# Layer 1's seven-product MLP stage reordered, its input at 64 and its input sums at 0 bytes modulo 256 in SBUF

## The diff under test

The programs of ScalarE and VectorE in the seven-product stage are put in another order. At its opening the weight splits and the four input sums alternate; two weight sums are made earlier, inside the norm; the squaring and splitting of the plain quad's outputs is moved into the first quad of seven products. Outputs before squaring go to an array `av` of their own, in place of `scr[0]`, `scr[1]`, `sqb` and `acc`; `vsb` now is `scr[0]`. The sum of the second and fourth block is written over the raw slot of the second, not into `wsum[0]`, and the blocks of a quad arrive in another order (third and fourth exchanged). Two spacers of 192 bytes move `h3` from 192 to 64 and `ah` from 192 to 0 bytes modulo 256. TensorE's program is the same.

```diff
...
-B11, B12, B21, B22 = range(4)
+B11, B12, B22, B21 = range(4)
...
         a1 = [sb(n, [P, HALF, T], F32R, mlp1) for n in ("a1hi", "a1lo")]
-        sb("spacer6", [P, 16], F32, mlp1)
+        sb("spacer6", [P, 48], F32, mlp1)
         h3 = [sb(n, [P, KT, T], F32R, mlp1) for n in ("h3hi", "h3lo")]
+        sb("spacer7", [P, 48], F32, mlp1)
         ah = [sb(n, [P, 4, KT // 2, T // 2], F32R, mlp1) for n in ("ahhi", "ahlo")]
         wsum = [sb(f"wsum{i}", [P, D], F32, mlp1) for i in range(2)]
-        vsb = sb("vsb", [P, T], F32, mlp1)
         dsh = sb("dsh", [P, KT // 2], F32, mlp1)
+        vsb = scr[0]
         mlp1.close()
...
         sb("above1", [P, 8 * T], F32, early1)
         a32 = sb("a32", [P, 4, KT // 2, T // 2], F32, early1)
         early1.close()
+        values1 = ExitStack()
+        sb("below2", [P, 48 + HALF * T], F32, values1)
+        av = sb("av", [P, HALF, T], F32, values1)
+        values1.close()
...
+        def outputs(t, tl, pos):
+            n_tile, th = ((0, 0), (1, 1), (1, 0), (0, 1))[pos]
+            return t[:, 4 * tl + n_tile:4 * tl + n_tile + 3:2, part(th)]
...
-                used = [(t_rdy, 4 * i + 1), (t_rdy, 4 * i + 3), (t_rdy, 4 * i + 4), (w_lo, item(q - 1, 5) + 1)]
-                for j in range(4):
-                    sp.wait_ge(*used[j])
+                summed = {B11: 1, B12: 3, B22: 3, B21: 4}
+                lowered = {B11: 0, B12: 4, B22: 5, B21: 3}
+                for j in (B11, B12, B21, B22):
+                    sp.wait_ge(t_rdy, 4 * i + summed[j])
+                    sp.wait_ge(w_lo, item(q - 1, lowered[j]) + 1)
                     weight(q, j)
...
-                    at, t = {1: (1, 0), 2: (2, 1), 4: (3, 0), 6: (4, 1)}[s]
+                    at, t = {1: (1, wsum[0][:, :]), 2: (2, wsum[1][:, :]), 4: (3, raw[:, B12, :]), 6: (4, wsum[1][:, :])}[s]
                     act.wait_ge(t_rdy, 4 * i + at)
-                    S.activation(whi[:, n % 4, :], wsum[t][:, :], ACT.Copy).then_inc(w_hi, 1)
+                    S.activation(whi[:, n % 4, :], t, ACT.Copy).then_inc(w_hi, 1)
...
+                def split_ff(n, value, high):
                     act.wait_ge(ff_r, n + 1)
-                    S.activation(t[:, :], t[:, :], ACT.Square).then_inc(ff_sq, 1)
-                def upper_ff(n0, tl, pos):
-                    n_tile, th = ((0, 0), (1, 1), (1, 0), (0, 1))[pos]
-                    act.wait_ge(ff_sq, n0 + pos + 1)
-                    S.activation(a[0][:, 4 * tl + n_tile:4 * tl + n_tile + 3:2, part(th)], pairs(out_of[pos][:, :]),
-                                 ACT.Copy).then_inc(ff_hi, 1)
-                def plain(quad):
-                    for j in range(4):
-                        n = 32 * layer + j
-                        act.wait_ge(pe_blk, item(quad, j) + 1)
-                        if layer or j >= 2:
-                            act.wait_ge(ff_lo, n - 1)
-                        S.activation(scr[j % 2][:, :], ps[j][:, :], ACT.Relu).then_inc(ff_r, 1)
-                        hi_behind(quad, j)
-                        squared(n, scr[j % 2])
-                        act.wait_ge(ff_sq, n + 1)
-                        S.activation(tile(a[0], j), scr[j % 2][:, :], ACT.Copy).then_inc(ff_hi, 1)
+                    S.activation(value, value, ACT.Square).then_inc(ff_sq, 1)
+                    act.wait_ge(ff_sq, n + 1)
+                    S.activation(high, value, ACT.Copy).then_inc(ff_hi, 1)
...
+                def input_high(m):
+                    act.wait_ge(ah_32, m + 1)
+                    S.activation(ah[0][:, m, :, :], a32[:, m, :, :], ACT.Copy).then_inc(ah_hi, 1)
+                def plain_evict(quad, j):
+                    act.wait_ge(pe_blk, item(quad, j) + 1)
+                    S.activation(tile(av, j), ps[j][:, :], ACT.Relu).then_inc(ff_r, 1)
...
                     late = tl > 0 and seven(quad - 1)
+                    opening = tl > 0 and not late
                     act.wait_ge(pe_blk, item(quad, 0) + 1)
+                    if opening:
+                        act.wait_ge(ff_r, 32 * layer + 4)
                     S.activation(ps[y_][:, :], ps[x_][:, :], ACT.Copy, scale=-1.0).then_inc(y_seed, 1)
+                    if opening:
+                        input_high(2)
                     hi_behind(quad, 0)
                     if late:
-                        upper_ff(n0 - 4, tl - 1, 2)
-                        evict(quad - 1, n0 - 4, 3)
+                        evict(quad - 1, tl - 1, n0 - 4, 3)
+                        squared(tl - 1, n0 - 4, 3)
+                    if opening:
+                        plain_squared(0)
                     act.wait_ge(pe_blk, item(quad, 1) + 1)
                     if i:
                         act.wait_ge(w_out_sb, i)
                     S.activation(vsb[:, :], ps[v_][:, :], ACT.Copy).then_inc(v_out, 1)
                     hi_behind(quad, 1)
-                    if late:
-                        squared(n0 - 1, acc)
-                        upper_ff(n0 - 4, tl - 1, 3)
+                    if opening:
+                        plain_squared(1)
+                        input_high(3)
                     hi_behind(quad, 2)
+                    if opening:
+                        plain_squared(2)
+                        plain_squared(3)
                     hi_behind(quad, 3)
-                    evict(quad, n0, 0)
-                    squared(n0, scr[0])
+                    evict(quad, tl, n0, 0)
+                    squared(tl, n0, 0)
                     hi_behind(quad, 4)
-                    upper_ff(n0, tl, 0)
+                    evict(quad, tl, n0, 1)
+                    squared(tl, n0, 1)
                     hi_behind(quad, 5)
-                    evict(quad, n0, 1)
-                    squared(n0 + 1, scr[1])
-                    evict(quad, n0, 2)
+                    evict(quad, tl, n0, 2)
+                    squared(tl, n0, 2)
                     hi_behind(quad, 6)
-                    upper_ff(n0, tl, 1)
-                    squared(n0 + 2, sqb)
                     if not seven(quad + 1):
-                        upper_ff(n0, tl, 2)
-                        evict(quad, n0, 3)
-                        squared(n0 + 3, acc)
-                        upper_ff(n0, tl, 3)
-                for s in range(4):
-                    act.wait_ge(ah_32, s + 1)
-                    S.activation(ah[0][:, s, :, :], a32[:, s, :, :], ACT.Copy).then_inc(ah_hi, 1)
-                plain(base)
+                        evict(quad, tl, n0, 3)
+                        squared(tl, n0, 3)
+                hi_behind(base, 0)
+                input_high(0)
+                plain_evict(base, 0)
+                hi_behind(base, 1)
+                input_high(1)
+                plain_evict(base, 1)
+                hi_behind(base, 2)
+                plain_evict(base, 2)
+                hi_behind(base, 3)
+                plain_evict(base, 3)
                 for half in range(2):
                     for tl in range(1 - half, 4):
+                        if half == 0 and tl == 2:
+                            act.wait_ge(ah_lo, 4)
...
-                of = (raw[:, B11, :], wsum[0][:, :], wsum[1][:, :], raw[:, B21, :], wsum[0][:, :], raw[:, B22, :],
+                of = (raw[:, B11, :], wsum[0][:, :], wsum[1][:, :], raw[:, B21, :], raw[:, B12, :], raw[:, B22, :],
                       wsum[1][:, :])[s]
                 dve.wait_ge(w_hi, n + 1)
                 V.tensor_tensor(wlo[:, n % 4, :], of, whi[:, n % 4, :].bitcast(F32), ALU.subtract).then_inc(w_lo, 1)
...
                     dve.wait_ge(t_rdy, 4 * i + 1)
                     ins = V.tensor_tensor(wsum[1][:, :], wsum[0][:, :], raw[:, B22, :], ALU.add)
                 elif m == 3:
-                    ins = V.tensor_tensor(wsum[0][:, :], raw[:, B12, :], raw[:, B22, :], ALU.add)
+                    ins = V.tensor_tensor(raw[:, B12, :], raw[:, B12, :], raw[:, B22, :], ALU.add)
...
+                    if kept(n):
+                        weight_sum(q0 + 3, 1)
+                        weight_sum(q0 + 3, 2)
...
                     late, on = tl > 0 and seven(quad - 1), seven(quad + 1)
-                    if late:
-                        lower_ff(n0 - 4, tl - 1, 2)
+                    opening = tl > 0 and not late
                     lower_behind(quad, 0)
-                    weight_sum(quad, 4)
-                    lower_behind(quad, 1)
-                    if late:
-                        lower_ff(n0 - 4, tl - 1, 3)
-                    dve.wait_ge(pe_blk, item(quad, 2) + 1)
-                    dve.wait_ge(v_out, i + 1)
-                    V.tensor_tensor(ps[v_][:, :], ps[y_][:, :], vsb[:, :], ALU.add).then_inc(z_seed, 1)
-                    lower_behind(quad, 2)
-                    lower_behind(quad, 3)
-                    if on:
+                    if opening:
+                        dve.wait_ge(pe_blk, item(quad, 2) + 1)
+                        dve.wait_ge(v_out, i + 1)
```

(157 more changed lines are left out.)

## What the kernel has to compute

```python
def sqrelu_mlp(h, w1, w2):
    a = jax.nn.relu(h @ w1)
    return (a * a) @ w2
...
        h = modulate(x, norm2_w[i], sh2, sc2)
        x = x + g2[:, None, :] * sqrelu_mlp(h, mlp_w1[i], mlp_w2[i])
```

## The kernel as it stood

| | before |
|---|---|
| time, median of 3 | 1368.43 us |
| time of the profiled execution | 1368.77 us |
| its span on the core | 1367.0 us |
| TensorE (matmul) busy | 1337.8 us, 98% of the span |
| VectorE busy | 831.9 us, 61% |
| ScalarE busy | 556.7 us, 41% |
| mean granted TensorE clock | 0.994 |

### Its profile

The page is one execution under the profiler, slowest core; times in us unless marked ns, Lnnn a source line. Parts: engine busy times, 40 slices in busy tenths (PEclk is TensorE's granted clock), DMA queues, the critical chain, the costliest instruction groups (busy, mean ns, idle before and its releaser), DMA issues.

```text
span 1367.0 us, 22617 instructions
## 1 busy us (share of the span) xinstructions
PE 1337.8 (98%) x8566; PEld 1186.3 (87%) x8566; DVE 831.9 (61%) x1482; ACT 556.7 (41%) x866; POOL 172.2 (13%) x220
## 2 busy tenths in 40 slices
PE   7999999999999999999999999999997999999997
PEld 6889898989988888888899898987797988899887
DVE  6785666656775556663366667666668832478333
ACT  5624241414533113432236454535446732267321
POOL 7351515241100000000001101010020000000000
PEclk9999999999999999999999999999998999999999
DMA  9363434313465556552214232322222333233311
GB/s 368 143 217 123 139 116 145 120 53 94 144 219 175 184 184 234 195 186 92 93 63 156 63 93 68 103 63 72 69 63 78 107 112 105 65 105 122 110 62 62
DMA packets 47506, 169.58 MB, mean 124 GB/s; under 512 B 5168, under 2 KB 7344, under 8 KB 46912
## 3 DMA queue, kind: packets, MB, share of 16 engines
q1 hardware_dynamic: 46816, 164.21, 36.3%
q10 hardware_dynamic: 608, 4.23, 0.9%
HBM read 166.29 MB, written 2.13 MB: 123 GB/s over the span
## 4 chain that ended last, share of the span: by engine, by line
PE 87%; DVE 7%; ACT 3%; issue 3%; POOL 0%; DMA 0%; ACTq 0%; DVEq 0%; POOLq 0%
PE bank L1038 20%; PE bank L1040 20%; PE bank L1039 20%; PE bank L1156 4%; PE bank L1157 4%; PE bank L1158 4%; PE bank L1235 2%; PE bank L1495 2%; PE bank L1465 2%; DVE wlo L1657 1%; PE bank L1479 1%; PE bank L1254 1%; PE bank L1224 1%; ACT whi L480 1%; ACT whi L476 1%
## 5 line engine op out<-in xcount | busy, mean ns | idle before, releaser
L463 ACT ACTIVATE whi<-raw 128x1024 fp32r<-128x1024 f32 x176 | 185.6, 1055 | 248.7 <-PE bank L1040 230.8
L1649 DVE TENSOR_TENSOR wlo<-raw,whi 128x1024 fp32r<-128x1024 f32 x177 | 219.2, 1252 | 11.1 <-ACT whi L463 11.1
L962 POOL TENSOR_TENSOR rst<-ssq,mhalf 128x8 f32<-128x8 f32 (+2 forms) x29 | 42.8, 1485 | 1066.9 <-DVE ssq L1593 892.1
L1038 PE MATMUL bank<-a1hi,whi 128*128 128x512 f32 (+1 forms) x288 | 105.7, 367 | 0.3
L1038 PE MATMUL bank<-h1hi,whi 128*128 128x512 f32 (+1 forms) x288 | 105.5, 366 | 0.0
L1038 PE MATMUL bank<-a0hi,whi 128*128 128x512 f32 (+1 forms) x288 | 105.4, 366 | 0.0
L1040 PE MATMUL bank<-a1hi,wlo 128*128 128x512 f32 (+1 forms) x288 | 105.3, 366 | 0.0
L1039 PE MATMUL bank<-a1lo,whi 128*128 128x512 f32 (+1 forms) x288 | 105.3, 365 | 0.0
L1039 PE MATMUL bank<-h1lo,whi 128*128 128x512 f32 (+1 forms) x288 | 105.3, 365 | 0.0
L1039 PE MATMUL bank<-a0lo,whi 128*128 128x512 f32 (+1 forms) x288 | 105.2, 365 | 0.0
L1040 PE MATMUL bank<-a0hi,wlo 128*128 128x512 f32 (+1 forms) x288 | 105.2, 365 | 0.0
(11 more groups left out here) (313 smaller groups left out, 3559.0 us busy)
## 6 DMA issues: line engine op xcount, KB each, us to landing
raw<-stream SPq DMA_DIRECT2D x208, 512.0 KB, 4.2
mring<-mod_rows SPq DMA_DIRECT2D x80, 512.0 KB, 3.7
modf<-mod_rows SPq DMA_DIRECT2D x16, 512.0 KB, 15.2
fb<-negf ACTq DMA_DIRECT2D x4, 1024.0 KB, 6.3
x<-x_t SPq DMA_DIRECT2D x4, 512.0 KB, 5.8
out_t<-x SPq DMA_DIRECT2D x8, 256.0 KB, 2.2
wf<-w_forget SPq DMA_DIRECT2D x1, 512.0 KB, 4.6
par<-params SPq DMA_DIRECT2D x1, 86.0 KB, 2.0
```

Source lines behind the costliest of these rows:

```text
L463: S.activation(whi[:, slot_of(quad, j, more), :], raw[:, j, :], ACT.Copy).then_inc(w_hi, 1)
L962: G.tensor_tensor(rst[:, at:at + n], ssq[:, at:at + n], mhalf[:, 0:n], ALU.pow).then_inc(done, 1)
L1038: PE.matmul(out, wh, hh[0], start=first, stop=False, skip_group_check=shared)
L1649: V.tensor_tensor(wlo[:, w, :], raw[:, j, :], whi[:, w, :].bitcast(F32), ALU.subtract).then_inc(w_lo, 1)
```

## Measured

| | before | after |
|---|---|---|
| time, median | 1368.6 us (4 runs, 1366.8 to 1369.26) | 1358.99 us (4 runs, 1358.33 to 1359.15) |
| span of the profiled execution | 1367.0 us | 1357.4 us |
| VectorE / ScalarE busy | 831.9 / 556.7 us | 831.1 / 559.6 us |
| mean granted TensorE clock | 0.994 | 0.996 |

What follows compares the result with a forecast made beforehand. The prediction took TensorE to set the end nearly alone in layer 1's MLP. Waits 7 us plus clock 3.5 less new waiting 1.5 made 9 us off 1368.4, hence 1359.5 us, range 1354.5 to 1366.

Steps and rivals of the forecast that it cites:

- Main cause: Opening of layer 1's seven-product stage: TensorE's waiting can go, by alternating weights and input sums and putting seeds before squaring.
- Waits: Opening of the seven-product stage: 7 of 9.2 us of TensorE's waiting to go, against 1.5 us of new waiting.
- the four of these, 2.0 us: Opening of the seven-product stage: TensorE waits 2.0 us in four waits for VectorE's seed of the second bank.
- The new waits: First quad of products: third and fourth input sums, their lows and four plain lows on busy VectorE add 1.5 us.
- The 2.3 us wait for a negated seed: Opening of the seven-product stage: TensorE waits 2.3 us for ScalarE's negated seed, part of the 9.2 us.
- Clock: Two windows holding the waits, at clock 0.83 and 0.91: some 3.5 us of clock loss should go with them.
- Addresses: New addresses of h3 and its sums in the seven-product stage: counted as nothing.
- the reason given: Why h3's new address counts as nothing: h3 at the old one streams without gaps already.
- The way to the slower side: Offsets 64 and 0 or shared buffers slow 1,368 matmuls by 8 ns each, 11 us, ending at 1371; slower 0.06.
- the sum of 9: Whole kernel: 7 us of waits plus 3.5 us of clock less 1.5 us of new waiting, 9 us off 1368.4.

## Afterwards

### Why the prediction was right, and where its terms were off

The prediction said 1359.5 us and 9 us of gain; measured were 1358.99 and 9.6. Its cause held. Of its terms, one wait counted as removed only moved, the clock was put 1.4 us too high, and one wait was overlooked.

**Main cause, as predicted: TensorE no longer waits for queues of VectorE and ScalarE at the opening of the seven-product stage.** The stage opens behind the plain quad, the four weight blocks that are multiplied as they are. Before the change VectorE made four input sums and their four low halves (4.63 us for the lows alone) ahead of the first product's low weights, and TensorE waited 4.9 us for these. The reordering alone, at the old addresses, took 1359.93 us against 1368.07, 8.1 us of the gain. With only the inputs' sums and halves put ahead of the weights again, in otherwise the changed kernel, the wait came back with 5.2 us and the granted clock was 0.83 again in that window: 1364.46 us, 5.5 us more than the changed kernel. ScalarE's queue was the second fault behind that: with the first product's weight split alone moved forward in the kernel before, TensorE waited 4.5 us in two waits for ScalarE to empty the banks of the plain quad, and the one run took 1366.24 us, which is not told from the fastest runs of the kernel before (1366.26).

**Waits: expected 7 us gone less 1.5 us of new ones, 5.5 net; measured about 6.1 of these, and 0.7 of another.** By the gaps between starts of matmuls, in excess of the usual spacing, waits of 9.1 us in and ahead of the first three quads became 4.2 us (4.9 gone), and 1.2 us in the last four quads became none. The last part was in the trace, as short waits for VectorE's seed of a bank (a sum written into PSUM that a later product adds to). The prediction put the four of these, 2.0 us, at the opening; they stood at 1071, 1091, 1219 and 1259 us, in the second and third quad and in the second half. The new waits were put on VectorE's fuller queue in the first quad; what was measured there is 0.5 us, and the larger ones are in the second quad: 2.2 us for the negated seed on ScalarE (a finished bank copied with its sign changed) and 1.1 us for VectorE's seed. The 2.3 us wait for a negated seed was thus not removed, as the prediction had it; it was moved one quad on. Its cause (ScalarE emptying, squaring and splitting while it waits for VectorE's weight sums) is read from the two queues and was not tested. Not in the prediction at all were two gaps of 0.37 us, 5 us into the second matrix's matmuls of each half, where TensorE needed the low half of the last output (VectorE finished it at 1105.4 us; the next matmul began at 1105.65). They stand in each trace with the old order of evictions and in none with the new one; no run tested them apart.

**Clock: expected 3.5 us, measured 2.1.** Before, two products ran behind waits with their matmuls 202.6 and 187.0 ns apart on average in place of 117.8: (84.8 + 69.2) x 23 = 3.5 us, so the size of the loss was right. That all of it would go was wrong: behind the wait that moved one product ran at 178.7 in place of 118.7 ns, 1.4 us.

**Addresses: expected nothing; 0.9 us against the new order at the old addresses, about nothing against the kernel before.** TensorE streams two operands in this stage, its input h3 and sums of blocks of it. Moving h3 to 64 and its sums to 0 bytes modulo 256 changed the spacing of matmuls of 256 columns from 117.8 ns to 113.0 to 114.8 on h3 and 118.7 on the sums. Alone they took the kernel before from 1368.07 to 1367.41 us, which its interval (0.9988 to 1.0007) does not tell from nothing; on top of the reordering, from 1359.93 to 1358.99, where the intervals of the two ratios overlap and the spacings carry the reading. Against the kernel before the gain is hidden: ten of its 49 products (24 matmuls each) ran at 113.5 ns at the old addresses, behind waits that the new order removed, 1.1 us less than at 117.8; at the new ones all 49 together take 0.9 us less. That is from one profiled execution of each. That nothing came of the addresses in sum was thus luck. The step that failed was the reason given, that h3 streamed without gaps already: without a wait is not at the best rate. The way to the slower side that was named, 8 ns for each of 1,368 matmuls, was several times too large: the worst pair of addresses tried, both at 0, cost 2.8 us over the changed kernel, 2 ns for each.

So the sum of 9 was near since its errors offset each other: 1.4 us too much for the clock, against 0.6 too little for the waits that were listed, 0.7 for the one that was not, and 0.6 us by which the plain quad began earlier, outside the stage. In the two profiled executions these terms make 6.1 + 0.7 + 2.1 + 0.6 = 9.5 of the 9.6 us. The 0.6 us is no larger than executions of one kernel differ (the kernel before: 1366.8 to 1369.26).

### What to carry to other kernels

Where one engine is the bottleneck and still waits at the seam of two stages, list what stands ahead of the awaited instruction in its engine's queue and ask which of it is needed later; then look at the next engine's queue, since the second fault is hidden by the first. Count a wait as removed only if its new place has been worked out; one that only moves can keep its cost in clock, as here. For an operand that TensorE streams hundreds of times, compare starts per matmul at two or three addresses modulo 256: it is a change of one spacer, and here the worst pair tried was 2.8 us of 1359 behind the best. Look at how many products run at each level, too: at one address there can be two.

### What the hardware showed that I had not expected

- The rate of back-to-back fp32r matmuls of 256 columns, at full granted clock and without waits, took several levels: 113.0 to 113.5, 117.8, 118.7 and 120.0 ns. An operand at 0 bytes modulo 256 ran at 118.7 or 120.0. With both operands at 64 both 113 and 117.8 were seen, each for whole quads; with both at 192 mostly 117.8, but ten products of the kernel before ran at 113.5, and there the level changed at waits of 0.2 to 0.8 us. The Trainium skill, "TensorE: Matmul & The Clock Gate", section "Back-to-back issue gap", gives N / 2.4 + 2.5 ns for an isolated gap, by which 256 columns would be an estimated 109.2 ns; no stretch here reached it, and the measurement decides. The same section says that in a stream with weight loads both operations set the spacing; of TensorE's operands these runs changed only the address of the streamed one, so whether the weight load takes part is not shown.
- A wait does not always cost clock. With the order of the change and both addresses at 192, TensorE waited 2.1 us at nearly the same place, and the window kept its clock at 1.00; with the addresses of the change, a wait of 2.2 us was followed by 0.93. This is from single profiled executions, one of each kernel, so the addresses are not shown to be the reason: the mean granted clock was 0.996, 0.998, 0.998 and 0.996 in the four runs of the changed kernel alone. The window with both addresses at 192:

```profile
1040.00:1060.00 20.00, 16.75 (x138) 16.13 (x136) 16.08 (x19) 17.11 (x26) 0.00 (x0) 1.00 0.24 79
```
